# Features-by-tokens load of x, late inverse roots, and a gate product in four column groups, in a two-block kernel

**Profile.** One profiled execution on the slowest core, in us unless ns is written; L12 is line 12 of the kernel. 1 busy time (PEld: TensorE's weight loads), 2 busy tenths in 40 slices (PEclk: granted clock), 3 DMA queues, 4 the chain that ended last, 5 costly groups with the idle time before them and its releaser, 6 DMA issues.

```text
span 428.4 us, 5242 instructions; the slowest of 8 cores (419.2 to 428.4 us)
## 1 busy us (share of the span) xinstructions
PE 340.5 (79%) x2126; PEld 148.2 (35%) x2128; DVE 149.3 (35%) x363; ACT 71.9 (17%) x135; POOL 90.9 (21%) x102
## 2 busy tenths in 40 slices
PE   6999998999999879999987767978617654555664
PEld 2768654556465423333322213633200000011111
DVE  0211386241383421201102227432898776400000
ACT  3102463114641100000010100313210000000000
POOL 1000005500100010000000000103275665656630
PEclk9799999999999996999998998988955555556555
DMA  7999999998525658999999999999299999999990
GB/s 208 314 333 307 270 319 340 329 340 324 200 98 159 234 184 268 307 318 341 337 322 350 341 333 339 338 336 317 71 255 324 325 331 319 310 293 319 316 307 30
DMA packets 22505, 122.17 MB, mean 285 GB/s; under 512 B 2640, under 2 KB 3152, under 8 KB 12112
## 3 DMA queue, kind: packets, MB, share of 16 engines
q1 hardware_dynamic: 12976, 88.07, 62.8%
q0 software_dynamic: 9216, 33.56, 24.8%
q10 hardware_dynamic: 288, 0.20, 0.1%
HBM read 121.56 MB, written 0.13 MB: 284 GB/s over the span
## 4 chain that ended last, share of the span: by engine, by line
PE 21%; DMA 18%; POOL 13%; issue 12%; DVE 3%; POOLq 1%; SPq 0%; ACT 0%; DVEq 0%
PE psum L368 16%; DMA ring<-in_stream 15%; POOL ring L1139 13%; DMA ring<-in_v,arena 2%; PE psum L384 1%; PE psum L363 1%; PE psum L375 0%; SPq L330 0%; PE psum L641 0%; PE psum L578 0%; POOLq L1139 0%; PE psum L665 0%; PE psum L664 0%; PE psum L392 0%; DVE arena L1501 0%
## 5 line engine op out<-in xcount | busy, mean ns | idle before, releaser
L375 PE MATMUL psum<-ring,arena 128*32 128x256 f32 x448 | 47.4, 527 | 27.6 <-DMA ring<-in_v,arena 22.0
L368 PE MATMUL psum<-ring,xT 128*64 128x512 f32 x256 | 63.6, 644 | 6.3 <-DMA ring<-in_stream 5.4
L839 PE MATMUL psum<-arena 128*128 128x512 bf16 x62 | 31.4, 609 | 28.3 <-DVE ring L1557 28.0
L1557 DVE SCALAR_TENSOR_TENSOR ring<-ring,psum 128x1024 f32<-128x1024 f32 x32 | 38.9, 1220 | 10.7 <-DMA ring<-in_u,arena 9.8
L1139 POOL DMA_INDIRECT ring<-in_u,arena x32 | 32.4, 1013 | 29.8 <-issue 27.0
L368 PE MATMUL psum<-ring,arena 128*64 128x512 f32 x160 | 37.3, 597 | 0.0
L1139 POOL DMA_INDIRECT ring<-in_v,arena x32 | 32.1, 1003 | 22.4 <-issue 22.1
L368 PEld LDWEIGHTS psum<-ring,xT 128*64 128x64 f32 x256 | 18.2, 146 | 44.9 <-issue 32.0
L375 PEld LDWEIGHTS psum<-ring,arena 128*32 128x32 f32 x448 | 12.0, 128 | 60.4 <-DMA ring<-in_v,arena 49.1
L445 PE MATMUL psum<-ring,arena 128*128 128x512 f32 x64 | 30.0, 604 | 0.0
L413 PE MATMUL psum<-arena,ring 128*128 128x256 f32 x128 | 29.8, 391 | 0.0
(11 more groups left out here) (318 smaller groups left out, 349.3 us busy)
## 6 DMA issues: line engine op xcount, KB each, us to landing
ring<-in_stream SPq DMA_DIRECT2D x79, 1024.0 KB, 29.1
consts<-in_consts SPq DMA_DIRECT2D x1, 1177.5 KB, 16.5
arena<-in_x SPq DMA_DIRECT2D x2, 512.0 KB, 5.3
arena<-in_keys SPq DMA_DIRECT2D x1, 1024.0 KB, 28.3
rows<-in_rows SPq DMA_DIRECT2D x2, 384.0 KB, 33.9
ring<-in_u,arena POOLq DMA_INDIRECT x32, 11.2
ring<-in_v,arena POOLq DMA_INDIRECT x32, 11.1
h<-in_x_last SPq DMA_DIRECT2D x1, 256.0 KB, 34.3
```

Of the source, the lines that this page charges most:

```text
L368: mm = mm_(bank[b][c * L:(c + 1) * L, :], lhsT, w[:, c * HALF:(c + 1) * HALF], start=first, stop=last)
L375: mm = mm_(bank[b][rs, 0:QUART], lhsT, w[:, q * QUART:(q + 1) * QUART], start=first, stop=last)
L839: mm = mm_(psum[n % 2][:, c * HALF:(c + 1) * HALF], part_sum[:, n % PAIRS, :], xparts[:, c * HALF:(c + 1) * HALF], start=True, stop=True)
L1557: V.scalar_tensor_tensor(row, row, 1.0, psum[n % 2][:, :], ALU.mult, ALU.mult, accum_out=dots[:, n:n + 1]).then_inc(S["dot_done"], 1)
```

**Old kernel.**

- time, median of 3 runs: 428.88 us (428.12 to 430.02)
- time of the profiled execution: 430.23 us
- its span, slowest core (all cores 419.2 to 428.4): 428.4 us
- TensorE, VectorE, ScalarE, GpSimd busy: 340.5, 149.3, 71.9, 90.9 us
- one load of a tile of x (512 KB), issue to landing: 5.3 us
- bytes moved by DMA on the core: 122.17 MB at a mean of 285 GB/s

**Reference program.**

```python
def rms_norm(x, w):
    xf = x.astype(jnp.float32)
    xf = xf * lax.rsqrt(jnp.mean(xf * xf, axis=-1, keepdims=True) + EPS)
    return (xf * w.astype(jnp.float32)).astype(x.dtype)

hn = rms_norm(h, pre_mix_norm[i])                         # (1, 256, 1024)
proj = jnp.einsum('btd,dc->btc', hn, w_in[i])             # q, k, v, z, a, b, f, i, q_hg, g_hg
qkv = jax.nn.silu(causal_depthwise_conv(qkv, gdn_conv[i]))            # 4 taps over tokens
beta = jax.nn.sigmoid(b_gdn)                                          # 4 heads
g_dec = -jnp.exp(gdn_a_log[i]) * jax.nn.softplus(a_gdn + gdn_dt_bias[i])
o_a = gated_delta_rule_chunked(q_a, k_a, v_a, g_dec, beta)
o_b = hgrn2_chunked(jax.nn.silu(q_hg), k_b, i_hg, log_f)              # f, i, q_hg
```

**Modification.** x is loaded a second time, as features by tokens, straight into hT, in two parts of 256 and 768 KB, the first ahead of the stream; x by tokens comes after tiles 2 and 3, in one load. VectorE multiplies hT by the norm's gains and TensorE starts its products with it. The inverse roots are applied afterwards: to the key and value products by four VectorE operations from PSUM into `raw` (with the roots as a row on all partitions, made by a matmul of ones with a diagonal), to the gate product in its small tokens-by-heads form, and to the other products as the scale of their evictions. The first tile of the stream has a load and a semaphore of its own. The gate product is made in four column groups, which the product that turned it to tokens now also adds up (`quadsum`). The host lays out x in both forms.

```diff
         @block.sync
-            for t in range(NT):
-                sp.dma_start(xw[:, t, :], x_in[t * P:(t + 1) * P, :]).then_inc(x_in_sem[t], 16)
-                if t == 0:
-                    sp.dma_start(consts[:, 0:P], consts_in[:, 0:P]).then_inc(S["ident_in"], 16)
+            sp.dma_start(hT[:, 0:2, :].rearrange("p k t -> p (k t)"), xT_in[:, 0:2 * T]).then_inc(x_in_sem[0], 16)
             sp.dma_start(cols[:, :], cols_in).then_inc(S["cols_in"], 16)
-            for g in range(0, G_END, 2):
+            sp.dma_start(ring[:, 0, :], stream_in[0][:, 0:D]).then_inc(S["first_in"], 16)
+            sp.dma_start(ring[:, 1, :], stream_in[0][:, D:]).then_inc(slot_full[0], 16)
+            sp.dma_start(hT[:, 2:, :].rearrange("p k t -> p (k t)"), xT_in[:, 2 * T:]).then_inc(x_in_sem[1], 16)
+            for g in range(2, G_END, 2):
...
                 if g == 2:
-                    sp.dma_start(consts[:, P:], consts_in[:, P:]).then_inc(S["consts_in"], 16)
+                    sp.dma_start(consts[:, 0:3 * P], consts_in[:, 0:3 * P]).then_inc(S["ident_in"], 16)
+                    sp.dma_start(xw.rearrange("p t d -> p (t d)"), x_in).then_inc(S["x_tok"], 16)
+                if g == 4:
+                    sp.dma_start(consts[:, 3 * P:], consts_in[:, 3 * P:]).then_inc(S["consts_in"], 16)
...
         @block.tensor
-            keep_warm(14)
-            pe.wait_ge(S["ident_in"], 16)
-            for t in range(NT):
-                pe.wait_ge(S["normed_done"], t + 1)
-                for k in range(KD):
-                    mm = nc.tensor.transpose(bank[k // 2][:, k % 2 * T + t * P:k % 2 * T + (t + 1) * P],
-                                             normed[:, t, k * P:(k + 1) * P], ident)
...
+            keep_warm(13)
             for b in range(4, 8):
                 open_bank(b)
-            pe.wait_ge(S["hT_out"], KD)
+            keep_warm(1, 0)
...
             for k in range(KD):
-                w = tile(G_KV + k)
+                pe.wait_ge(S["hT_out"], k + 1)
+                if k:
+                    w = tile(G_KV + k)
+                else:
+                    pe.wait_ge(S["first_in"], 16)
+                    w = ring[:, 0, :]
...
                 if k == 1:
-                    for n in range(KD):
-                        mm = mm_(bank[0][0:8, 0:T], wab[:, n, :], hT[:, n, :], start=n == 0, stop=n == KD - 1)
+                    pe.wait_ge(S["hT_out"], KD)
+                    for i in range(2):
+                        for j in range(4):
+                            mm = mm_(bank[0][j * OWN:j * OWN + 8, 0:T], wab[:, 4 * i + j, :], hT[:, 4 * i + j, :], start=i == 0, stop=i == 1)
                     mm.then_inc(S["ab_full"], 1)
                 if k == 2:
+                    pe.wait_ge(S["ident_in"], 16)
                     pe.wait_ge(S["ab_dve"], 1)
                     for t in range(NT):
-                        mm = nc.tensor.transpose(bank[1][:, 8 + t * 8:16 + t * 8], sb_junk[0:8, t * P:(t + 1) * P], ident[0:8, 0:8])
+                        mm = mm_(bank[1][:, 8 + t * 8:16 + t * 8], ab_rows[:, t * P:(t + 1) * P], const("quadsum")[:, 0:8], start=True, stop=True)
                     mm.then_inc(S["ab_full"], 1)
                 if k == 4:
+                    pe.wait_ge(S["ab_dve"], 2)
+                    for t in range(NT):
+                        mm_(bank[3][:, t * P:(t + 1) * P], ones, rs_diag_x[:, t, :], start=True, stop=True)
+                    for c in range(2):
+                        mm = mm_(bank[3][c * L:(c + 1) * L, T:T + 1], ident[:, L:P], rstd_x[:, 1:2], start=True, stop=True)
+                    mm.then_inc(S["ab_full"], 1)
+                if k == 5:
                     pe.wait_ge(S["consts_in"], 16)
                     pe.wait_ge(S["gdec_done"], 1)
...
         @block.scalar
+            act.wait_ge(S["x_tok"], 16)
             for t in range(NT):
-                act.wait_ge(x_in_sem[t], 16)
-                A(normed[:, t, :], xw[:, t, :], ACT.Square, scale=D ** -0.5, accum_out=ssq_x[:, t:t + 1]).then_inc(S["x_sq"], 1)
-            act.wait_ge(S["cols_in"], 16)
-            for k in (0, 1, 4, 5):
-                act.wait_ge(S["xT_full"], k // 2 + 1)
-                A(hT[:, k, :], bank[k // 2][:, k % 2 * T:(k % 2 + 1) * T], ACT.Copy, scale=col("pre_mix", k)).then_inc(S["hT_out"], 1)
+                A(xsq, xw[:, t, :], ACT.Square, scale=D ** -0.5, accum_out=ssq_x[:, t:t + 1]).then_inc(S["x_sq"], 1)
+                act.wait_ge(S["x_sq"], t + 1)
...
-            act.wait_ge(tiles_done, G_KV + 8)
             for m in range(2 * NH):
-                A(conv[:, m, :], bank[4 + m // 2][:, m % 2 * T:(m % 2 + 1) * T], ACT.Copy,
+                if m % 2 == 0:
+                    act.wait_ge(S["gcum_out"], m // 2 + 3)
+                A(conv[:, m, :], raw[:, m, :], ACT.Copy,
                   scale=col("gdn_conv", (NH + m) * GDN_TAPS + 3)).then_inc(S["tap_out"], 1)
...
-                    A(fsb[:, 1, :], bank[1], ACT.Copy).then_inc(S["fi_out"], 1)
+                    A(fsb[:, 1, :], bank[1], ACT.Copy, scale=rstd_x[:, 1:2]).then_inc(S["fi_out"], 1)
...
         @block.vector
-            for t in range(NT):
-                dve.wait_ge(S["x_rstd"], t + 1)
-                V.tensor_scalar(normed[:, t, :], xw[:, t, :], rstd_x[:, t:t + 1], None, ALU.mult).then_inc(S["normed_done"], 1)
             dve.wait_ge(S["cols_in"], 16)
-            for k in (2, 3, 6, 7):
-                dve.wait_ge(S["xT_full"], k // 2 + 1)
-                V.tensor_scalar(hT[:, k, :], bank[k // 2][:, k % 2 * T:(k % 2 + 1) * T], col("pre_mix", k), None, ALU.mult).then_inc(S["hT_out"], 1)
+            for k in range(KD):
+                if k in (0, 2):
+                    dve.wait_ge(x_in_sem[k // 2], 16)
+                V.tensor_scalar(hT[:, k, :], hT[:, k, :], col("pre_mix", k), None, ALU.mult).then_inc(S["hT_out"], 1)
             dve.wait_ge(S["ab_full"], 1)
-            V.tensor_copy(sb_junk[0:8, 0:T], bank[0][0:8, 0:T]).then_inc(S["ab_dve"], 1)
+            V.tensor_copy(ab_rows, bank[0][:, 0:T]).then_inc(S["ab_dve"], 1)
+            dve.wait_ge(S["ident_in"], 16)
+            dve.wait_ge(S["x_rstd"], NT)
+            V.tensor_tensor(rs_diag_x, over(ident, NT), spread(rstd_x, P), ALU.mult).then_inc(S["ab_dve"], 1)
             dve.wait_ge(S["ab_full"], 2)
-            ab = bank[1][:, 8:24].rearrange("p (t j h) -> p t j h", t=NT, j=2)
+            link(V.tensor_tensor(abr.rearrange("p (t n) -> p t n", t=NT), bank[1][:, 8:24].rearrange("p (t n) -> p t n", t=NT),
+                                 spread(rstd_x, 8), ALU.mult))
...
             dve.wait_ge(S["gcum_full"], 2)
-            V.tensor_copy(lasts, bank[2][:, 0:24]).then_inc(S["gcum_out"], 1)
+            V.tensor_copy(lasts, bank[2][:, 0:24])
+            dve.wait_ge(S["ab_full"], 3)
+            V.tensor_copy(rstd_last, bank[3][:, T:T + 1])
+            V.tensor_copy(rs_row, bank[3][:, 0:T]).then_inc(S["gcum_out"], 1)
+            dve.wait_ge(S["gcum_out"], 2)
+            dve.wait_ge(tiles_done, G_KV + 8)
+            for b in range(NH):
+                V.tensor_tensor(raw[:, 2 * b:2 * b + 2, :], bank[4 + b].rearrange("p (m t) -> p m t", m=2), over(rs_row, 2), ALU.mult)\
+                    .then_inc(S["gcum_out"], 1)
             for m in range(0, 2 * NH, 2):
...
-                        src = bank[4 + m // 2][:, i % 2 * T:(i % 2 + 1) * T]
+                        src = raw[:, i, :]
```

More of the change, by code:

```diff
@@ L84 @@
 _at = 0
-for _name, _n in (("ident", P), ("ones", P), ("pairsum", P), ("quadsum", P), ("split_sum", OWN), ("tri", P), ("same", P), ("upper", P),
+for _name, _n in (("ident", P), ("ones", P), ("quadsum", P), ("pairsum", P), ("split_sum", OWN), ("tri", P), ("same", P), ("upper", P),
                   ("ident64", CH), ("last_own", P), ("last_even", P), ("last_odd", P),
@@ L94, with build @@
 N_EMB, N_MIXED, N_PRE_MLP, N_MLP, N_MIX2, N_FFN2, N_FINAL = range(7)
-def build(nc, x_in, x_last_in, halo_in, cols_in, consts_in, rows_in, rows_q_in, keys_in, stream_in, u_in, v_in, out):
+def build(nc, x_in, xT_in, x_last_in, halo_in, cols_in, consts_in, rows_in, rows_q_in, keys_in, stream_in, u_in, v_in, out):
     ctx = ExitStack()
@@ L140, in build @@
         xw = area(NT, D)
-        normed = area(NT, D)
+        rs_row = area(T)
+        rs_diag_x = area(NT, P)
+        ab_rows = area(T)
+        taken[0] = 3 * D
+        xsq = area(D)
+        taken[0] = 0
+        raw = area(2 * NH, T)
         taken[0] = 0
@@ L268, in small @@
             return stat[:, stat_at[0] - n:stat_at[0]]
-        ssq_x, ms_x, rstd_x = small(2), small(2), small(2)
+        ssq_x, ms_x, rstd_x, rstd_last, abr = small(2), small(2), small(2), small(1), small(16)
         neghalf = small(16)
@@ L282, in build @@
         lnbeta = logs[:, 8:16]
-        names = """ident_in consts_in cols_in zeroed x_sq x_rstd normed_done xT_full hT_out tap_out conv_out
+        names = """ident_in consts_in cols_in zeroed x_sq x_rstd first_in hT_out tap_out conv_out
```

(68 more changed lines are left out.)

**Predicted.** TensorE, not the weight stream, was taken to pace the stretch up to 66 us. Products ending 8 us earlier, minus a net loss near 2 us for scaling, gave 6 us: 423.0 us, range 419.5 to 427.0.

**Outcome.** Change in run time: -1.0%.

| | before | after |
|---|---|---|
| time, median of 5 runs | 428.88 us (428.06 to 430.02) | 425.10 us (423.36 to 425.58) |
| ratio, 95% interval | | 0.990 (0.987 to 0.993) |
| time of the profiled execution | 430.23 us | 423.36 us |
| its span, slowest core (all cores) | 428.4 us (419.2 to 428.4) | 421.6 us (417.3 to 421.6) |

The kernel is 3.8 us faster. The two profiled executions lie 6.9 us apart, since the one before is the slowest of its runs and the one after the fastest; so what follows goes by medians over the eight cores of each trace. Times are medians of all executions; the ratios leave out those in a slow state, in which the cores of one die showed a lower granted clock.

A forecast was written before the change was run, and what follows sets the result against it.

The forecast's parts named there:

- The products start near 8.8 us: Key and value products, after 18 warming matmuls: start some 6.3 us earlier than 15.10 us, if tile 0 and its features are there.
- At a clock that had dropped ... 0.6 us: First two tiles of the products: 8.04 us at a dropped clock, expected at twice 3.70 us without the gap; 0.6 us gained.
- The gate product: Gate product as 16 passes in column groups at 106 ns: from 3.62 us to 1.7 us, 1.9 us gained.
- The sum at the end of the products: Key and value products end near 41 us instead of 48.92 us, 8 us earlier.
- the way feared to a slower end: x by tokens comes late, the decay chain holds TensorE in the products, the clock drops, the scaling adds: 431.5 us; slower 0.05.
- the small products for the roots and the steps between the tiles: Extra small products on TensorE before the products end: cost about 0.8 us.
- a net loss near 2 us: VectorE scales four banks before the convolution taps, 2.8 us; ScalarE's copies overlap and taps may be cheaper: net loss near 2 us.
- taps from SBUF might be cheaper: Convolution taps on VectorE, 10.46 us before: may be a little cheaper from SBUF, counted within the net loss near 2 us.
- It should reach the end: The 6 us gained at the head should reach the kernel's end, as earlier tile releases restart the weight stream earlier.
- the full ring: From a quarter of the span DMA idles, slices at 2 to 5 tenths, the ring being full until TensorE releases tiles.
- the extra megabyte of x is free: The extra 1 MB of x fits into the DMA's idle time while the ring is full.

**Why the prediction held, and where its sum was off.**

The forecast was 423.0 us with a range of 419.5 to 427.0, against 428.88 us before; 425.1 us was measured, and 3.8 us were gained where 5.9 were forecast. The direction and the mechanism were right. Most steps that were off are sizes; one, the clock ahead of the first tiles, had the wrong sign, and one, that the lead reaches the end, held for the median core but not for the slowest, which the time counts.

**The main cause: TensorE paces the head of the kernel, and the change gives it a lead of 5.2 us there.** Half of the lead is the earlier start. The median core starts the key and value products at 8.93 us instead of 14.89, since they no longer wait for the norm of x, the transposes and their evictions; of these 6.0 us, waits and clock take 0.8 back, small products 1.0 and the scaling 1.5, and 2.6 us are left. The other half is the gate product in four column groups, 2.6 us. With 38 more warming matmuls that put the start back to 15.2 us, the kernel was 1.1 us slower than before (ratio 1.0026, 1.0006 to 1.0047) instead of 3.8 us faster. What the column groups give without the early start, the scaling and the rest of the change take back.

**"The products start near 8.8 us", "if tile 0 is there".** The number was right by luck. 18 warming matmuls were sized at the 0.43 us of the first 14 before; in fact 13 took 4.68 us and the following four 1.03 us, and on the slowest core the warming was over at 6.75 us. The cores then waited for the load of tile 0, 2.0 us in the median and 3.74 us at most, and the two errors cancelled. On four cores a wait of 0.7 to 1.4 us for the remaining features came behind tile 1.

**"At a clock that had dropped ... 0.6 us" back: this step failed, even in its sign.** It rested on one core, the slowest, where the granted clock was 0.50 from 15 to 17 us and the first two tiles had taken 8.04 us. By the medians they took 7.25 us before (14.89 to 22.14), so there was almost nothing to win: two tiles in a row at the full clock take 7.15 us, less than twice the 3.70 us of one. After, the same stretch took 8.08 us by the medians. On four cores it held the wait for the features. On two, which had waited over 3 us for tile 0, the clock dropped and the two tiles took 8.83 us. Only on the other two did it take 7.1 us. So 0.8 us were lost, where 0.6 us of gain had been counted. For the same reason the baseline was too late: that core ended its products at 48.92 us, the median core at 48.00. The forecast that they would end near 41 us came true (41.33), but from that late baseline.

**The gate product: more than forecast.** It was to go from 3.62 to 1.7 us. 3.62 us became 1.05, a gain of 2.6 us where 1.9 had been worked out. Alone in the kernel before, the column groups took 3.1 us (ratio 0.9926, 0.9908 to 0.9944) and, on another chip, 2.6 us (0.9939) off. The Trainium skill, page "TensorE: Matmul & The Clock Gate", section "Part 3: Packing small matmuls — row/col tiling", gives a speedup of 2.38 for three column tiles; the trace here has 3.62 / 1.05 = 3.4 for four, which agrees in kind.

**The sum at the end of the products: 8 us forecast, 6.7 measured.** That x by tokens comes so late that the decay chain holds TensorE, the way feared to a slower end, did not happen: from the gate product to the end of the products seven of eight cores took 24.2 to 24.4 us, against 25.8 or 25.9 before, and the eighth (27.0) waited for the weight stream. The sum: 5.96 (start) - 0.83 (waits and clock) + 2.57 (gate product) - 1.03 (the small products for the roots and the steps between the tiles, 0.8 forecast) = 6.67 us, by the medians.

**The scaling: "a net loss near 2 us".** It was 1.5 us: the lead shrank from 6.67 us to 5.17 at the first level of the delta rule, and with the four operations left out the stretch between the two is 1.5 us shorter again. In the time, leaving them out brought 0.9 to 1.4 us (by ratios of two chips). The operations took 2.48 us where 2.8 had been forecast. That taps from SBUF might be cheaper did not come true: 24 of them took 10.54 us against 10.46 from PSUM.

**"It should reach the end": the step that failed most, and only in the slowest core.** A lead of 5.2 us came to 3.8 us of time. The time counts the slowest core; in the median core the lead arrived whole. On a chip where both kernels ran side by side, the median of the eight cores' spans fell by 5.4 us (424.5 to 419.1, means of 22 and 5 executions), while the slowest core lay 2.4 us above that median before and 3.6 us after. The gain was uneven there: 1.8 and 2.5 us on cores 0 and 1, 8.1 and 7.2 us on cores 4 and 6. In the kept trace of the kernel after from that chip the slowest core, core 0, started the output projection at 143.36 us, ahead of the median core (144.12). It fell behind in the second block: from one norm's sum to another it took 44.4 us (233.5 to 277.9), where the median core took 39.5, and between 230 and 280 us its TensorE waited 10.3 us for the weight stream, against 5.7 to 8.6 us on the other cores. This suggests, and no run shows by itself, that an earlier TensorE helps less on a core whose stream is late there; why it is late stays open.

The runs don't show that the full ring absorbed the lead: taking 5.05 us of it away by the late start cost 5.3 us (by ratios of two chips), and on one chip 3.46 us of lead between two variants of the kernel after came to 3.5 us of time. A cost of about 1 us that doesn't show in TensorE's head may remain: with the late start, TensorE was level with the kernel before at the first level (70.50 against 70.62 us) and at the output projection (149.07 against 149.19), and the time still was 1.1 us above it, with an interval from 0.3 to 2.0, though the two traces are of different chips. The prediction had held that the extra megabyte of x is free; one unused megabyte in the kernel before measured 0.5 us more, between -0.3 and +1.3, and nothing in the median core. It may be part of the cost; what makes the rest stays open.

**What to carry to other kernels.**

Where a per-token factor stands ahead of a product, start the product without it and put the factor into the evictions that are there anyway: from the first level to the output projection, where such evictions lie, the kernel took 78.6 us with the factor and without it. Where it needs operations of its own on the chain (here four, 1.5 us) it costs. Size the steps on the median core, not on the one that ended last: single-core rows held a lost clock and a late end that the other cores didn't have. But the time counts the slowest core, and of 5.4 us in the median core 3.8 us showed in it. Products with a few output columns belong into column groups, above all on an engine that sets the pace: that small part alone was worth 2.6 to 3.1 us.

**What the hardware showed that was not expected.**

The wait for tile 0 differs from core to core of one execution, from 1.1 to 3.7 us, and the two longest (3.17 and 3.74 us) took TensorE's clock with them. The timelines of core 0, which waited 2.34 us, and of core 5, which waited 3.74 us, in the kernel after:

```profile
8.79 7.14 PE L419 MATMUL psum<-arena,ring 128*128 128x256 f32 x32 [2.34 <-DMA ring<-in_stream]
```

```profile
10.08 8.83 PE L419 MATMUL psum<-arena,ring 128*128 128x256 f32 x32 [3.74 <-DMA ring<-in_stream]
```

The windows of core 5 show why the same 32 instructions took 1.7 us more (window, TensorE busy, weight loads, VectorE, ScalarE and GpSimd busy, granted clock, DMA share, GB/s):

```profile
7.00:9.00 2.00, 0.00 (x0) 0.00 (x0) 0.62 (x2) 0.00 (x0) 0.00 (x0) 1.00 0.95 298
9.00:11.00 2.00, 0.92 (x3) 0.84 (x4) 0.00 (x0) 0.00 (x0) 0.00 (x0) 0.87 1.07 358
11.00:13.00 2.00, 2.00 (x6) 1.56 (x6) 0.00 (x0) 0.00 (x0) 0.00 (x0) 0.50 0.98 190
13.00:15.00 2.00, 2.00 (x9) 1.69 (x8) 0.94 (x4) 0.00 (x0) 0.00 (x0) 0.78 1.03 300
15.00:17.00 2.00, 2.00 (x11) 1.77 (x10) 0.73 (x3) 0.00 (x0) 0.00 (x0) 1.00 0.97 311
```

The engine did nothing from 6.3 to 10.1 us, and the granted clock was then 0.50 (1.2 of 2.4 GHz) from 11 to 13 us, while it was already working; it completed 6 matmul records in those 2 us, and 11 in the 2 us from 15 on. The warming was long enough to bring the clock up, but it ended before the data came. A long wait was not needed for this: core 4 waited 1.08 us for tile 0 and ran its first two tiles in 7.14 us, but around its gate product it waited 0.67 and 1.15 us. The granted clock then was 0.50 from 19 to 21 us, and tile 2 took 5.38 us instead of 3.72.
